# More spare slab buffers, one bias load ahead of a rotation, and a few stages moved by a step

### Which function is being tuned?

```python
proj = x @ w_in + b_in
qa, ka, va, ga, qb, kb, vb, gb, qi, ki, wi = jnp.split(proj, SPLIT_IDX, axis=-1)
ya = chunk_relpos_attention(qa, ka, va, rel_bias)        # group A: 8 heads, band of 9 chunks of 64 keys
qb, kb, qi, ki = rope(qb), rope(kb), rope(qi), rope(ki)
yb = indexed_sparse_attention(qb, kb, vb, qi, ki, wi, topk)  # group B: 8 heads, one shared key and value,
                                                         # the indexer's 256 best keys of each query
y = jnp.concatenate([ya * silu(ga), yb * silu(gb)], -1) @ w_out
ple = sigmoid(x @ w_pg + b_pg) * (p_i @ w_ple)
return layer_norm(ALPHA * x + y + ple, ln_g, ln_b)
```

### What does the change do?

Eight spare raw slots take the place of six. Two lie in the masks' tile (free after the choice of keys is masked and after the last banded head's minimum), four in the part of x that V7's first slab is the last to use, and two in the part that is free after V7. To make room, a sparse head's output goes where its query was. GpSimd issues GB1's bias load before it rotates QB1, no longer after. The first sparse head's stages stand one step sooner, as do the last banded head's second value transposition and value product; the indexer keys' transpositions stand one and two steps later, and the first banded head's second value transposition one step later. GpSimd's load of ln_b waits for the last users of the two slots in the masks' tile.

```diff
-RAW, SPLIT, SPARE, LEAD = 5, 4, 6, 3
+RAW, SPLIT, SPARE, LEAD = 5, 4, 8, 3
...
+MASK_SLOTS, HALF_SLOTS = (RAW + 2, RAW + 3), tuple(range(RAW + 4, RAW + 8))
+SPARE_AFTER = (0, 1) + (2,) * 4 + (3,) * 2
...
-        _slots += range(RAW + 2, RAW + 2 + SPARE)
-    _slot = min(_slots, key=lambda i: (_users.get(i, LATE_SLAB - 1 if i >= RAW + 2 else i - RAW - 2), i))
+        _slots += [i for i in range(RAW + 2, RAW + 2 + SPARE) if i not in MASK_SLOTS or _n < FIRST_SLAB["OB0"]]
+    _slot = min(_slots, key=lambda i: (_users.get(i, LATE_SLAB + SPARE_AFTER[i - RAW - 2] if i >= RAW + 2 else i - RAW - 2), i))
...
-    stages += [(k0 + 3, ("ki_turn", 0)), (k0 + 4, ("ki_turn", 1)), (k0 + 5, ("kb_rope",)), (k0 + 7, ("masks",))]
+    stages += [(k0 + 4, ("ki_turn", 0)), (k0 + 6, ("ki_turn", 1)), (k0 + 5, ("kb_rope",)), (k0 + 7, ("masks",))]
...
-            ... (spare + 3 + (0 < n < H_A - 1), ("v_turn", n, 1))]
+            ... (spare + 3 + (n < H_A - 1) - (n == H_A - 1), ("v_turn", n, 1))]
...
-            at = v1 + 3 if n == 0 else end[b] + 6
+            at = v1 + 3 if n == 0 else end[b] + 6 - (n == H_A - 1)
...
-        at = e + 3 + B_PERIOD[0] * i // B_PERIOD[1]
+        at = e + (3 + B_PERIOD[0] * i // B_PERIOD[1] if i else 2)
...
-    B_AT = {"k": 0, "v": SEQ, "y": 2 * SEQ, "q": 3 * SEQ, "slabs": 4 * SEQ}
+    B_AT = {"k": 0, "q": SEQ, "half_slabs": 2 * SEQ, "v": 4 * SEQ, "y": 5 * SEQ, "slabs": 6 * SEQ}
...
-        at = slice(B_AT["y"] + k * P, B_AT["y"] + (k + 1) * P)
+        at = B_AT["y"] + k * P if k < H_A else B_AT["q"] + (k - H_A) * P
...
                 if RAW_PREVIOUS[n] is not None:
                     wait_lo(sp, RAW_PREVIOUS[n])
+                elif RAW_SLOT[n] == MASK_SLOTS[0]:
+                    sp.wait_ge(pick_mask_ok, 1)
+                elif RAW_SLOT[n] == MASK_SLOTS[1]:
+                    sp.wait_ge(low_ok, H_A)
+                elif RAW_SLOT[n] in HALF_SLOTS:
+                    x_half_free(sp)
                 elif RAW_SLOT[n] >= RAW + 2:
                     sp.wait_ge(proj_done, DONE_AT["V7"])
...
+                    if step[1] == "QB1":
+                        bias_load("GB1")
                     pool.wait_ge(bank_read, DONE_AT[step[1]])
                     rotate_own(nc.gpsimd, ch, HEAD_DIM // 2, D_IDX // 2).then_inc(row_ready, 1)
...
-                if s == (3, 0) and b in BIASED[1:]:
+                if s == (3, 0) and b in BIASED[1:] and b != "GB1":
                     bias_load(b)
```

More of the change, by code:

```diff
@@ L179, in make_schedule @@
             spare = k1 + 1 if n == 0 else end[b]
-            stages += [(end[b], ("v_evac", n)), (spare + 2 - (n == H_A - 1), ("v_turn", n, 0)), (spare + 3 + (0 < n < H_A - 1), ("v_turn", n, 1))]
+            stages += [(end[b], ("v_evac", n)), (spare + 2 - (n == H_A - 1), ("v_turn", n, 0)), (spare + 3 + (n < H_A - 1) - (n == H_A - 1), ("v_turn", n, 1))]
             first, late = (k1 + 4, 0) if n == 0 else (start[b] + 1, 1)
@@ L430, in raw_of @@
             return row[:, (slot - RAW) * SLAB:(slot - RAW + 1) * SLAB]
-        slot -= 2
-        at = (slot - RAW) % 2 * X_COLS + B_AT["slabs"] + (slot - RAW) // 2 * SLAB
+        if slot in MASK_SLOTS:
+            at = (slot - MASK_SLOTS[0]) * SLAB
+            return late[:, at:at + SLAB]
+        first, at = (HALF_SLOTS[0], "half_slabs") if slot in HALF_SLOTS else (HALF_SLOTS[-1] + 1, "slabs")
+        at = (slot - first) % 2 * X_COLS + B_AT[at] + (slot - first) // 2 * SLAB
         return x_home[:, at:at + SLAB]
@@ L528, in y_parts @@
     def y_parts(k):
-        at = slice(B_AT["y"] + k * P, B_AT["y"] + (k + 1) * P)
-        return x_hi[:, at], x_lo[:, at]
+        at = B_AT["y"] + k * P if k < H_A else B_AT["q"] + (k - H_A) * P
+        return x_hi[:, at:at + P], x_lo[:, at:at + P]
     def score_cols(head):
@@ L651, in _ @@
                     pool.dma_start(ln_g, io["ln_g"].partition_broadcast(P)).then_inc(ln_in, 16)
-                    pool.wait_ge(pick_mask_ok, 1)
-                    pool.wait_ge(low_ok, H_A)
+                    for slot in MASK_SLOTS:
+                        wait_lo(pool, max(n for n in range(N_SLABS) if RAW_SLOT[n] == slot))
                     pool.dma_start(ln_b, io["ln_b"].partition_broadcast(P)).then_inc(ln_in, 16)
```

### What does the profiler show before the change?

One profiled execution on the slowest core, in us unless ns is written; L12 is line 12 of the kernel. 1 busy time (PEld: TensorE's weight loads), 2 busy tenths in 40 slices (PEclk: granted clock), 3 DMA queues, 4 the chain that ended last, 5 costly groups with the idle time before them and its releaser, 6 DMA issues.

```text
span 578.4 us, 8643 instructions; the slowest of 8 cores (572.2 to 578.4 us)
## 1 busy us (share of the span) xinstructions
PE 556.2 (96%) x3340; PEld 509.7 (88%) x3340; DVE 425.5 (74%) x633; ACT 281.1 (49%) x410; POOL 108.5 (19%) x80
## 2 busy tenths in 40 slices
PE   7999999999999999999999999999999799999993
PEld 5999999778999989989989989989988688888882
DVE  3778674995326687676788678677478879989997
ACT  4654323676422262362362262352366668786770
POOL 2000710005332025015007015019003100000000
PEclk9999999999999999999999999999999989999998
DMA  8978893999113158267268257265279999987961
GB/s 203 273 213 223 250 165 108 286 295 288 58 62 101 37 158 240 104 172 219 74 181 242 78 146 246 74 167 162 63 195 330 286 333 310 284 256 259 274 237 73
DMA packets 32585, 111.75 MB, mean 193 GB/s; under 512 B 3888, under 2 KB 6336, under 8 KB 32160
## 3 DMA queue, kind: packets, MB, share of 16 engines
q1 hardware_dynamic: 30240, 102.32, 59.9%
q0 software_dynamic: 2304, 8.88, 6.1%
HBM read 110.13 MB, written 1.05 MB: 192 GB/s over the span
## 4 chain that ended last, share of the span: by engine, by line
PE 81%; DVE 7%; DMA 6%; POOL 2%; issue 2%; ACT 1%; SPq 1%; DVEq 0%; ACTq 0%
PE banks L662 74%; PE banks L776 3%; PE banks L857 3%; DMA x_home<-in_w_slabs 2%; DVE slab_lo L1030 2%; DMA raw<-in_x_t 1%; DMA raw<-in_w_slabs 1%; DMA bias_row<-in_b_rows 1%; PE banks L858 1%; SPq L577 1%; PE banks L821 1%; ACT slab_hi L877 1%; PE banks L822 1%; DVE row L1323 0%; DVE row L1313 0%
## 5 line engine op out<-in xcount | busy, mean ns | idle before, releaser
L877 ACT CAST slab_hi<-raw 128x1024 fp32r<-128x1024 f32 (+2 forms) x135 | 127.2, 954 | 75.4 <-PE banks L662 49.5
L1030 DVE TENSOR_TENSOR slab_lo<-raw,slab_hi 128x1024 fp32r<-128x1024 f32 (+2 forms) x107 | 113.5, 1077 | 22.2 <-ACT slab_hi L877 13.4
L662 PE MATMUL banks<-slab_hi,x_hi 128*128 128x512 f32 (+3 forms) x330 | 124.6, 377 | 2.8 <-DVE x_lo L1025 1.7
L662 PE MATMUL banks<-x_hi,slab_hi 128*128 128x384 f32 (+1 forms) x512 | 121.0, 312 | 0.8 <-POOL slab_lo L625 0.7
L662 PE MATMUL banks<-slab_hi,x_lo 128*128 128x512 f32 (+3 forms) x330 | 121.4, 368 | 0.0
L662 PE MATMUL banks<-slab_lo,x_hi 128*128 128x512 f32 (+3 forms) x330 | 121.0, 367 | 0.0
L662 PE MATMUL banks<-x_hi,slab_lo 128*128 128x384 f32 (+1 forms) x512 | 119.2, 309 | 0.0
L662 PE MATMUL banks<-x_lo,slab_hi 128*128 128x384 f32 (+1 forms) x512 | 119.2, 309 | 0.0
L625 POOL TENSOR_TENSOR slab_lo<-raw,slab_hi 128x1024 fp32r<-128x1024 f32 x28 | 67.9, 2444 | 245.9 <-ACT slab_hi L877 245.9
L662 PEld LDWEIGHTS banks<-x_hi,slab_hi 128*128 128x128 f32 x512 | 79.8, 188 | 2.1 <-POOL slab_lo L625 1.3
L662 PEld LDWEIGHTS banks<-x_hi,slab_lo 128*128 128x128 f32 x512 | 79.3, 188 | 0.0
(11 more groups left out here) (200 smaller groups left out, 722.8 us busy)
## 6 DMA issues: line engine op xcount, KB each, us to landing
raw<-in_w_slabs SPq DMA_DIRECT2D x119, 512.0 KB, 6.5
x_home<-in_w_slabs SPq DMA_DIRECT2D x40, 512.0 KB, 8.3
row<-in_w_slabs SPq DMA_DIRECT2D x13, 512.0 KB, 7.0
raw<-in_x_t SPq DMA_DIRECT2D x11, 512.0 KB, 5.9
bias_row<-in_b_rows POOLq DMA_DIRECT2D x13, 256.0 KB, 6.9
row<-in_x_t SPq DMA_DIRECT2D x4, 512.0 KB, 6.7
raw<-in_w_first SPq DMA_DIRECT2D x12, 164.0 KB, 4.7
toeplitz<-in_toep POOLq DMA_DIRECT2D x8, 128.0 KB, 5.8
```

Source lines behind the costliest of these rows:

```text
L662: last = nc.tensor.matmul(o, ll if p == 2 else lh, rl if p == 1 else rh, start=first and p == 0 and opens, stop=final and p == 2 and closes)
L877: last = nc.scalar.copy(h, raw_of(n)[:, at])
L1030: last = nc.vector.tensor_tensor(l, raw_of(n)[:, at], f(h), ALU.subtract)
```

### How fast was the old version?

| what | value |
|---|---|
| time, median of 3 runs | 579.99 us (577.4 to 580.88) |
| profiled execution | 580.21 us, span of its slowest core (core 2) 578.4 us |
| spans of cores 0 to 7 | 578.3, 572.2, 578.4, 572.5, 573.0, 573.8, 576.5, 575.1 us |
| mean granted clock of cores 2 and 3 | 0.992 and 0.993 |
| PE busy | 556.2 us (96%) |
| DVE, ACT, POOL busy | 425.5, 281.1, 108.5 us |
| chain that ended last | PE 81%, DVE 7%, DMA 6%, POOL 2% |
| DMA share, core 2: 400 to 410, 410 to 421, 421 to 430 us | 0.37, 0.00, 0.81 |
| DMA share, core 2: 435 to 450 us, in steps of 5 | 1.01, 1.00, 0.99 |
| SyncE's queue waiting for V7's last product | 16.9 us, once |

### What did the forecast say?

TensorE's product chain was taken to set the end, busy 556.2 of 578.4 us. From 579.99 us, 5.8 (late gap) and 1.0 (early waits) came off, giving 573.2; a remainder of waits made it 573.5 us, range 571.0 to 577.5.

### Did it help?

New time over old: 0.9925, so faster.

The changed kernel takes 574.62 us (median of 19 runs, 18 of them between 573.2 and 577.4), against 578.97 us for the kernel before in 19 runs (18 between 577.3 and 580.9): a ratio of 0.9925, 95% interval 0.991 to 0.9939. That is 0.75% or 4.35 us faster. Some executions ran at a lower granted clock on one die or both, namely one of the 19 of each kernel and those on two of the chips used for experiments (means of 0.90 to 0.98 on the lowered dies), so they enter no ratio, and of the six kernels run on those two chips only waits are read.

The account below looks back on a forecast made before the run.

Parts of the forecast that it names:

- the late gap: Core 2, late: TensorE's 4.1 us wait for transposed probabilities plus 1.7 us of low clock, together 5.8 us, expected to go.
- the early moves: Early: later transpositions of indexer keys and the first banded head's second value block, to save about 1 us of TensorE waits.
- the low clock: Core 2, after the late wait: two stretches of 5 us at granted clocks of 0.87 and 0.79, costing 1.7 us.
- seven or so slabs: Weight loads of 0.5 MB each, claimed to move before V7 ends, into the DMA engines' idle stretch from 410 to 421 us.
- the gap goes on every core: Late value product: the wait and its low clock were expected to vanish on all cores, for 5.8 us.
- 5.8 us on core 2: 4.1 us of waits plus 1.7 us of low clock, taken off the kernel's time; core 3, without such wait, ended 5.9 us sooner.
- The base: Whole kernel: the time before the change, 579.99 us, from which the forecast subtracted its gains.
- the first sparse head, one step sooner: Slower case: its value product precedes VectorE's probabilities, bias stays late, near 582 us; slower by over 1% given 0.04.

### Why the prediction held in its mechanism and was too large in its gain

Predicted were 573.5 us in a range of 571.0 to 577.5, and chances of 0.58 for faster by over 1% and 0.38 for within 1%. Measured were 574.62 us, in the range, and a ratio of 0.9925: faster, but within 1%, so the larger chance went to the wrong case.

**The main cause.** Before, TensorE waited ahead of the second sparse head's value product because VectorE, in program order, added the bias of GB1 (the second gate block of the sparse heads) too late, and took up the next head's minimum only behind it: up to 35.5 us after the last transpositions of V7 (the last banded head's value block), where up to about 31.3 us costs nothing. Two delays added up to that: the bias was issued only after GpSimd's whole rotation of the query block QB1, and the slabs (the pieces of weights) that VectorE has to split came late and at different times on each core. After the change the bias is added after 31.8 us on every core, and the wait falls from between 0 and 3.8 us (mean 1.9) to 0.6 us.

- **That the late gap is due to the bias and the slabs: right, but they are not two shares of it.** The two delays draw on one slack: taken away alone they save 1.2 and 1.4 us of a mean wait of 1.9, more together than there is. With only the new slots (and the early moves) the waits were 0.7 us in the mean, at most 1.6, and the kernel took 0.9938 of the time before; with only the early bias (and the early moves) 0.5 us, at most 1.1, and 0.9954. With the bias alone put back into the changed kernel, VectorE waited up to 1.4 us for it on the four cores whose clock stayed near full (0.983 to 0.987), and TensorE at most 1.0 us.
- **That the low clock goes with the gap, 1.7 us: right.** The two stretches of 5 us on core 2 that ran at a granted clock of 0.87 and 0.79 now run at 1.00. Read by single microseconds, the clock of the kernel before stood at 0.50, the lower of its two levels (1.2 GHz), from 464 to 467 us, with TensorE busy throughout, so the stretches were priced rightly. The Trainium skill's page "TensorE: Matmul & The Clock Gate" (Part 1) says that TensorE's clock is gated between 1.2 and 2.4 GHz by how busy it has been. The rows agree so far as the clock fell behind an idle stretch of 3.75 us and stays up with one of 0.60, though not every wait lowered it (last section).
- **That seven or so slabs move before V7's end: wrong, four did.** The four new slots in x's first half, free once V7's first slab was used, were not reached, since the queue takes slots in a fixed order and stood 10.4 us before a raw slot that VectorE had not split. Four were enough: QB1's row, read 15.1 to 18.3 us after V7's transpositions before, is read 15.15 us after them on all cores, which is as early as any core had it.
- **That the gap goes on every core: nearly.** 0.6 us is left, the same on all cores, and it is made by a part of the change: with the first sparse head and the last banded head back at their steps, the wait was 0 on all eight cores and the ratio 0.9928. I had taken that move as harmless unless VectorE came late; the traces show that with it a slab's split on VectorE falls onto GpSimd's rotation (next sections).
- **That 5.8 us on core 2 are 5.8 us of the kernel's time: the step that was mis-sized.** For core 2 itself the price held: after V7's transpositions it needed 154.8 us before and 149.6 now, 5.2 us less, with 0.6 us of waiting left, and its span fell by 6.9 us (578.4 to 571.5). But the time is that of the slowest of eight cores, and I compared the slowest with one that had no gap, as if that one then set the end. The mean of the eight spans fell by only 3.3 us (575.0 to 571.7), 2 of them after V7, since cores 1, 3, 4 and 5 had 0 to 1.1 us of waiting to lose. And a new slowest core shows at once: core 1, at 574.0 us, where the other seven lie between 570.6 and 571.9. This is not that one execution: in the 18 executions of the changed kernel that enter the ratio the slowest is now one core, now another, at 572.9 us in the mean, where the mean of all eight is 571.3; in five of the kernel before, on another chip, these are 576.6 and 573.7. The execution that the forecast was read from was one of the longer ones (580.21 us, against a median of 578.97). Core 1's waits in the first 40 us of the profiled execution, with the first loads:

```profile
PE banks L677 <- DVE x_lo L1045: 2.4, 2, 1.8
PE banks L677 <- DVE x_lo L1040: 2.4, 1, 2.4
PE banks L796 <- DVE ident L1030: 1.2, 1, 1.2
```

  4.8 us go to x_lo, 1.9 to 3.8 us on the other cores, and behind one of these waits (1.81 us) its granted clock is 0.66 from 25 to 30 us, which costs another 5 x 0.34 = 1.7 us. It reaches V7's transpositions at 424.58 us, they between 420.3 and 422.3. From there to its end it needs 149.4 us, they 149.4 to 150.3. The change does nothing for these waits.
- **That the early moves bring about 1 us: right.** The waits for v_lo (0.9 us) and for the indexer's keys (0.3 us) are gone and one of 0.2 us came; the early moves alone show the same in their trace. V7's transpositions come 1.3 us sooner in the mean of the cores (423.3 to 421.9). No run gave a time for these moves alone, so their share of the 4.35 us is read from the traces only.
- **The base.** 579.99 us was a median of three runs; nineteen give 578.97. Of the 6.5 us that I took off, 4.35 us are measured. The base 1.0 us too high and the gain 2.1 us too large partly cancel: that the time is only 1.1 us off the forecast is in part luck.
- **That the first sparse head, one step sooner, could meet a late bias and make the kernel slower: it did not come.** The moved stages cost 0.6 us, not a wait as long as before plus a step, as the bias is there and VectorE is nearly on time.

### What carries over to other kernels?

When an engine that goes through its work in order reaches a stage late, look for all that made it late and for the slack that they share; removing one delay may be worth nearly as much as removing both (here, of a mean wait of 1.9 us, either left 0.7 us or less). A load that is issued by a busy compute engine belongs ahead of that engine's long work, as soon as its buffer is free. And a gain on the slowest of eight cores counts only down to the next slowest: read the gap on every core, and price it against the spread that will be left, not against the one core without a gap. A queue that takes its slots in order does not get to a free slot past a busy one, so when a slot is free says little without the order.

### What did the runs show of the hardware?

GpSimd and VectorE slow each other, and which of the two waits is not fixed. Rows of the changed kernel's timeline on core 2 (start us, us, engine, instruction; VectorE, then GpSimd):

```profile
438.24 2.87 DVE L1045 TENSOR_TENSOR slab_lo<-x_home,slab_hi 128x1024 fp32r<-128x1024 f32 x1
...
438.58 0.75 POOL L549 TENSOR_TENSOR block_row<-block_row,own_tab 128x256 f32<-128x256 f32 x1
439.27 0.74 POOL L550 TENSOR_TENSOR block_row<-block_row,own_tab 128x256 f32<-128x256 f32 x1
```

A slab's split took 2.87 us while GpSimd's first two rotation steps beside it took 0.75 and 0.74 us; on all eight cores it took 2.86 or 2.87 us. With the bias load put back, so that the rotation begins at once after QB1's row is read, the same split of core 4 and GpSimd's steps beside it (VectorE, then GpSimd):

```profile
438.27 1.39 DVE L1043 TENSOR_TENSOR slab_lo<-x_home,slab_hi 128x1024 fp32r<-128x1024 f32 x1
...
437.84 0.74 POOL L549 TENSOR_TENSOR block_row<-block_row,own_tab 128x256 f32<-128x256 f32 x1 [35.41 <-DVE block_row L1137]
438.54 1.72 POOL L550 TENSOR_TENSOR block_row<-block_row,own_tab 128x256 f32<-128x256 f32 x1
```

Here GpSimd's second step waits (1.72 us) and VectorE hardly (1.39 us against 1.2 alone). The Trainium skill's page "GPSIMD Engine Reference" (1. Specifications) says that GpSimd shares its SBUF interfaces with VectorE and contends with VectorE's instructions that have two SBUF inputs; slab_lo has two, and the trace agrees, with 1.7 us lost at the wrong moment (2.87 against 1.2). That the moved stages bring the 0.6 us is shown, since it went when they were put back. That they do so through this split is supported, not isolated: with both the moved stages and the early bias, the split takes 2.87 us and VectorE comes to GB1's bias 31.8 us after V7's transpositions; with the moved stages and the bias late it takes 1.39 or 1.40 us, and VectorE is there after 30.85 us, its wait for the bias taken off, on each of the four cores whose clock stayed near full; with the early bias and the stages at their old steps the splits take 1.2 us, and it is there after 30.6 us on all eight.

The bias load of 256 KB, issued by GpSimd while SP's slabs hold the DMA engines at a share near 1, was waited for up to 9.8 us after its issue in the kernel before (core 0: 449.24 to 459.04) and up to 9.7 us with the new slots and the bias still behind the rotation (core 1: 443.75 to 453.46).

How far the clock falls does not follow the length of the wait: in the kernel before, core 6 waited 1.77 us and ran its stretch from 460 to 465 us at 0.69 (at 0.50, the lower level, from 462 to 465); core 7 waited 2.53 us and kept 1.00.
